# Decoder block on eight cores: score work ahead of gate and merge work on three engines, pooling differences one slot later, h2 stores ahead of x1 stores

## The edit

VectorE: in a gate slot `score_max` of this slot stands ahead of `merge` of the slot before; the four pooling differences stand in slots 1, 2, 4, 7 where they stood in 0, 1, 3, 6; `mlp_norm` of blocks 2 and 3 of the tile before stands in slots 0 and 2 (before: 2 and 5); the pre-norm of block 3 moves from the end of the w_out stage to gate slot 1, and the other pre-norms behind the residual. ScalarE: the first gate's eviction stands behind `exps`. GpSimd: window sums stand behind `prob_norm`. SyncE: h2 stores, residual loads and transposed loads stand ahead of the x1 and h stores. No operation is added or removed.

```diff
@@ sync_program
             if t >= 1:
+                if t < LAST:
+                    store_h2(t - 1, 2)
+                    load_res(t, 0)
+                if t + 2 < NT:
+                    norm_back(t + 2, 2)
                 store_x1(t - 1, 3)
-                store_h2(t - 1, 2)
-                if t < LAST:
-                    load_res(t, 0)
+                if t == LAST:
+                    store_h2(t - 1, 2)
+                if t + 2 < NT:
+                    norm_out(t + 2, 3)
...
             for b in range(1, 4):
-                if 0 <= t and t + 3 < NT:
-                    norm_out(t + 3, b - 1)
+                if 0 <= t < LAST - 1 and b >= 2:
+                    store_h2(t, b - 2)
+                    load_res(t, b)
+                if 0 <= t and t + 3 < NT and b >= 2:
+                    norm_back(t + 3, b - 2)
                 if t >= 0:
                     store_x1(t, b - 1)
                 if 0 <= t and t + 3 < NT:
-                    norm_back(t + 3, b - 1)
+                    norm_out(t + 3, b - 1)
...
@@ scalar_program
-                if t >= 0:
-                    gate(t, fo, 0)
                 if t == 0:
                     fuse(fo)
                 if 0 < a < NT and fo > 0:
                     exps(a, fo)
                 if t >= 0:
+                    gate(t, fo, 0)
                     gate(t, fo, 1)
@@ vector_program
             for fo in range(8):
+                if a < NT and (t >= 0 or fo > 0):
+                    score_max(a, fo)
                 if t >= 0 and fo > 0:
                     merge(t, fo - 1)
-                if a < NT and (t >= 0 or fo > 0):
-                    score_max(a, fo)
...
-                if 0 < a < NT and fo > 0 and fo in DIFF_AT:
+                if 0 < a < NT and fo in DIFF_AT:
                     pool_diff(a, DIFF_AT[fo])
-                if fo == 2 and 0 < t < LAST:
-                    mlp_norm(t - 1, 2)
-                if t == 0 and fo in NORMS_2:
-                    norm(2, NORMS_2[fo])
-                if fo == (5 if t < LAST else 1) and t > 0:
-                    mlp_norm(t - 1, 3)
                 if 0 < a < NT:
                     denominators(a, fo)
                 if fo == 0 and 0 < t < LAST:
+                    mlp_norm(t - 1, 2)
                     residual(t - 1, 3)
-                if fo == 0 and 0 < a < NT:
-                    pool_diff(a, DIFF_AT[fo])
+                if fo == 1 and 0 < t <= NT - 3:
+                    norm(t + 2, 3)
+                if t == 0 and fo in NORMS_2:
+                    norm(2, NORMS_2[fo])
+                if fo == (2 if t < LAST else 1) and t > 0:
+                    mlp_norm(t - 1, 3)
...
             for b in range(4):
-                if 0 <= t < NT - 3 and b >= 1:
-                    norm(t + 3, b - 1)
+                if 0 <= t < LAST - 1 and b > 1:
+                    mlp_norm(t, b - 2)
...
-                if 0 <= t < LAST and b > 1:
+                if t == LAST - 1 and b > 1:
                     mlp_norm(t, b - 2)
-                if 0 <= t < NT - 3 and b == 3:
-                    norm(t + 3, 3)
+                if 0 <= t < NT - 3 and b >= 1:
+                    norm(t + 3, b - 1)
@@
-    DIFF_AT = {0: 0, 1: 1, 3: 2, 6: 3}
+    DIFF_AT = {1: 0, 2: 1, 4: 2, 7: 3}
@@ pool_program
+                if fo == 1 and t > 0:
+                    root(MLP, t - 1, 3, "x1sq", EPS)
                 if t >= 0 and fo > 0:
                     merge(t, fo - 1)
-                if 0 < a < NT:
-                    for gi, st in WIN_AT.get(fo, ()):
-                        window(a, gi, st)
                 if t == 0 and fo in SQUARES_2:
                     root(PRE, 2, SQUARES_2[fo], "presq", EPS)
                 if a < NT and (t >= 0 or fo > 0):
                     prob_norm(a, fo)
+                if 0 < a < NT:
+                    for gi, st in WIN_AT.get(fo, ()):
+                        window(a, gi, st)
...
-                if fo == 1 and t > 0:
-                    root(MLP, t - 1, 3, "x1sq", EPS)
```

More of the change, by code:

```diff
@@ L417, in sync_program @@
                 if 0 <= t and t + 3 < NT:
-                    norm_back(t + 3, b - 1)
+                    norm_out(t + 3, b - 1)
                 if t == LAST:
                     store_h2(t, b - 1)
-                if 0 <= t < LAST and b >= 2:
+                if t == LAST - 1 and b >= 2:
                     store_h2(t, b - 2)
[L423 to L426, removed]
+                    load_res(t + 1, b - 2)
+                if t == LAST and b >= 2:
+                    load_res(t, b)
         sp.wait_ge(*ge("wo_mm", LAST, 3))
```

## The computation

```python
h = rmsnorm(x, g_mix_pre);  u_pool, q, k, v, gates = split(h @ w_in + b_in)
y_pool = multiscale_pool(u_pool)              # window means of 2, 4, 8, 16 minus u, then w_pool
y_attn = sliding_window_sink_attention(q, k, v)   # blocks of 128, window 128, 8 heads, 2 kv heads
g = sigmoid(gates)
merged = g_pool * (y_pool @ w_branch_pool) + g_attn * (y_attn @ w_branch_attn)
x = x + rmsnorm(merged @ w_out, g_mix_post)
h2 = rmsnorm(x, g_mlp_pre)
x = x + rmsnorm(square(relu(h2 @ w_up)) @ w_down, g_mlp_post)   # d_ff 4096
```

## Where the time went without the edit

| | us |
|---|---|
| three timed runs | 1638.96, 1639.97, 1653.09 |
| median | 1639.97 |
| the profiled execution, its own time | 1635.75 |
| its span in the profile | 1634.7 |
| PE busy in it | 1563.3 (96%) |
| DVE, ACT, POOL busy | 689.7, 547.8, 536.5 |

### Its profile

One profiled execution on the slowest core, in us unless ns is written; L12 is line 12 of the kernel. 1 busy time (PEld: TensorE's weight loads), 2 busy tenths in 40 slices (PEclk: granted clock), 3 DMA queues, 4 the chain that ended last, 5 costly groups with the idle time before them and its releaser, 6 DMA issues.

```text
span 1634.7 us, 25227 instructions; the slowest of 8 cores (1630.1 to 1634.7 us)
## 1 busy us (share of the span) xinstructions
PE 1563.3 (96%) x7928; PEld 719.5 (44%) x7928; DVE 689.7 (42%) x1113; ACT 547.8 (34%) x1334; POOL 536.5 (33%) x688
## 2 busy tenths in 40 slices
PE   3679999999999999999999999999999999999998
PEld 1334444444444444444444444444444444444443
DVE  4447565757665756635304124033042231330321
ACT  3346454555454545424203113022031130220320
POOL 2456565767675757421020020110200201102001
PEclk9879999999999999999999999999999999999999
DMA  8396566665665644476522020120220111301101
GB/s 187 89 168 137 140 137 163 142 161 137 149 161 131 140 85 123 161 236 224 147 78 52 27 92 12 52 77 1 78 52 18 73 39 39 91 1 54 50 1 65
DMA packets 103009, 162.23 MB, mean 99 GB/s; under 512 B 64096, under 2 KB 64096, under 8 KB 101856
## 3 DMA queue, kind: packets, MB, share of 16 engines
q1 hardware_dynamic: 100128, 132.81, 27.4%
q0 software_dynamic: 2752, 27.79, 10.4%
HBM read 125.45 MB, written 65.01 MB: 117 GB/s over the span
## 4 chain that ended last, share of the span: by engine, by line
PE 82%; DMA 4%; issue 4%; POOL 4%; DVE 3%; SPq 2%; ACT 1%; DVEq 0%; POOLq 0%; ACTq 0%
PE ps L686 14%; PE pb L581 9%; PE pa L706 7%; PE pt L686 7%; PE pv L686 7%; PE pa L707 7%; PE pb L706 6%; PE pb L707 6%; PE pa L596 5%; DMA xres<-x 3%; PE pb L489 3%; PE pa L610 2%; PE pa L611 2%; PE ps L518 2%; POOL ptmp L1190 2%
## 5 line engine op out<-in xcount | busy, mean ns | idle before, releaser
L1153 POOL TENSOR_SCALAR stats<-stats 128x1 f32<-128x1 f32 x127 | 34.3, 270 | 801.0 <-ACT tmp L884 691.0
L1124 DVE TENSOR_TENSOR act<-rl 128x512 bf16<-128x512 f32 x256 | 190.4, 749 | 220.6 <-ACT rl L869 219.7
L581 PE MATMUL pb<-hT,wmix 128*128 128x512 bf16 x1024 | 241.2, 380 | 0.3 <-DVE up L964 0.3
L686 PE MATMUL ps<-h2T,wup 128*128 128x512 bf16 x1024 | 231.5, 379 | 0.0
L706 PE MATMUL pa<-wdn,act 128*128 128x512 bf16 x512 | 194.0, 379 | 0.0
L707 PE MATMUL pa<-wdn,act 128*128 128x512 bf16 x512 | 194.0, 379 | 0.0
L706 PE MATMUL pb<-wdn,act 128*128 128x512 bf16 x480 | 181.9, 379 | 0.0
L707 PE MATMUL pb<-wdn,act 128*128 128x512 bf16 x480 | 181.9, 379 | 0.0
L686 PEld LDWEIGHTS ps<-h2T,wup 128*128 128x128 bf16 x1024 | 100.2, 98 | 120.8
L581 PEld LDWEIGHTS pb<-hT,wmix 128*128 128x128 bf16 x1024 | 93.1, 98 | 106.6 <-issue 12.1
L869 ACT ACTIVATE rl<-ps 128x512 f32<-128x512 f32 x128 | 76.4, 597 | 138.9 <-PE ps L686 136.3
(11 more groups left out here) (177 smaller groups left out, 2188.9 us busy)
## 6 DMA issues: line engine op xcount, KB each, us to landing
xres<-x SPq DMA_DIRECT2D x34, 512.0 KB, 5.4
xb<-x_d SPq DMA_DIRECT2D x32, 512.0 KB, 3.2
y<-xb SPq DMA_DIRECT2D x31, 512.0 KB, 2.6
xin<-x SPq DMA_DIRECT2D x30, 512.0 KB, 4.9
x_d<-xres SPq DMA_DIRECT2D x30, 512.0 KB, 3.2
h_d<-h2b SPq DMA_DIRECT2D x32, 256.0 KB, 3.0
s_wup<-w_up POOLq DMA_DIRECT2D x16, 512.0 KB, 7.1
s_wdn<-w_down POOLq DMA_DIRECT2D x16, 512.0 KB, 5.9
```

The lines of the kernel that those rows point to most:

```text
L581: m = pe.matmul(bank[2 + i], lhsT=wmix[:, fo, c0:c0 + 128], rhs=hT[:, t % 3, k, :], start=k == 0, stop=k == 7)
L686: m = pe.matmul(bank[4 + j % 4], lhsT=wup[:, j, k, :], rhs=h2T[:, t % 2, k, :], start=k == 0, stop=k == 7)
L1124: ve.tensor_tensor(out=act[:, j, :], in0=r, in1=r, op=ALU.mult).then_inc(*inc("act", t, j))
```

## Expected

The prediction took TensorE to bound the kernel, with 12.5 us of waits as the ceiling. It summed 1640 - 7 (shorter gate-stage waits) + 5 (new `fuse` wait in pass 0) = 1638 us, range 1630 to 1645 us.

## On the chip

New time over old: 0.9975, so close to no change.

| | before | after |
|---|---|---|
| timed runs | 20 | 20 |
| median, us | 1639.84 | 1635.1 |
| span of the profiled execution, us | 1634.7 | 1635.3 |

The ratio of after to before is 0.9975, with a 95% interval of 0.9963 to 0.9986: faster by 0.25%, some 4 us. In a few executions of any kernel the cores of one die show a lower granted clock and the time is longer (1873.94 us once, before); all ratios leave these out.

The account below looks back on a forecast made before the run.

Parts of the forecast that it names:

- TensorE bounds the kernel, and 12.5 us of named waits are the ceiling: Gate-stage starts, mostly passes 1 to 5: waits for exponentials 4.4 us, `pn` 3.2, masked transposes 2.5, post gain 2.4; ceiling 0.8%.
- 7 of the 12.5 us are won: Gate-stage starts: the change shortens these waits, but slots 1 and 2 get a norm each, so some wait stays; 7 us won.
- The gain comes from VectorE: one norm less ahead of the first slot brings `score_max` and the post gain forward: Gate slot 0: VectorE enters with one pre-norm less, bringing both forward; part of the 7 us, no size of its own.
- The score chain no longer queues behind merges and a pooling difference: Gate slots 1 and 2: score chain freed from two merges and a pooling difference; part of the 7 us.
- `fuse` waits 0.7 us in each of seven slots of pass 0, 5 us: Pass 0: the merge half freeing the pool-branch bank stands behind `score_max`; bank free some 0.7 us late, seven slots, 5 us.
- The w_out stage has nothing to give: The w_out stage: TensorE busy 39.88 of 40 us, so no gain was expected there.
- In the other passes the delay of the merge is hidden: Passes other than 0: the bank is wanted only after both gates, so the later merge costs nothing.

## Looking back

### Why the prediction was right in its time, and where its reasons failed

The forecast was 1638 us, no change that matters, in a range of 1630 to 1645; the median is 1635.1, 0.25% faster. It was a gain on TensorE's waits at the starts of the gate stages, less a new wait of `fuse` in pass 0.

**The main cause.** TensorE's named waits in the gate stages of passes 1 to 5 fell from 11.3 us (core 7, the slowest before) to 1.8 (the same core after), and that took two parts of the change together.

The first part is on VectorE and SyncE: residual loads that come in time, and norms and pooling differences in other places. The kernel with this part alone, the order within the gate slots being the old one on VectorE, ScalarE and GpSimd, took 1639.9 us, as before the change. TensorE's wait for the exponentials fell from 4.4 to 1.2 us between 190 and 620 us, those for the post gain (2.4) and the masked transposes (1.5) vanished, but the wait for the normalised probabilities (`pn`) grew from 3.0 to 8.3 us: GpSimd's window sums now waited for VectorE's later pooling differences, and `pn` stood behind them.

The second part is GpSimd's order, `pn` ahead of the window sums. With it and ScalarE's new order added, and VectorE's slot order still old, the kernel took 1626.5 us, and the wait for `pn` was 0.7 us. With GpSimd's order alone put back in the changed kernel, the time went from 1635.1 us to 1659.7 and TensorE's wait for `pn` from 1.8 to 18.2 us; with ScalarE's alone put back it went to 1636.5. So the gain isn't there without GpSimd's order. It mostly takes away a delay that the rest of the change brings, and not one of the kernel before, where `pn` started 0.2 us after its last input in seven of eight slots. That the moved differences bring the delay is read from the traces. Two things were not tried: GpSimd's order alone in the kernel before, and the pooling differences alone in their old places.

In the changed kernel the gate stages of passes 1 to 5 take 49.0 to 50.5 us on all eight cores; before, they took 50.0 to 52.6. On core 3 that is 10.4 us less in all, and most of it is paid back: 6.0 us by VectorE's new slot order, which makes `fuse`, the product that folds the pooling weights in pass 0, wait for the bank that the merge frees, and 2.6 us by longer w_out stages. So the kernel gained only 0.25%.

Point by point:

- *TensorE bounds the kernel, and 12.5 us of named waits are the ceiling.* Right. On core 3 the gate stages 1 to 5 add up to 257.2 us before and 246.8 after, 10.4 us less.
- *7 of the 12.5 us are won.* Too low by some 3 us for that core; the eight cores gained 8.0 to 11.6.
- *The gain comes from VectorE: one norm less ahead of the first slot brings `score_max` and the post gain forward.* In line with the runs, but not shown by itself: with the norms, the differences and SyncE's order changed, the waits for the exponentials and the post gain fell from 6.8 to 1.2 us together. How much of it the residual loads did, for which VectorE had waited 17.3 us, was not separated.
- *The score chain no longer queues behind merges and a pooling difference.* This step failed. With the merges back ahead of the score maximum on VectorE, everything else changed, the stages stayed short (48.9 us) and the kernel took 1626.5 us, the fastest of all.
- *The forecast has no term for GpSimd.* This was missed. Its window sums need the differences of VectorE, so with the differences one slot later they hold up `pn`, unless `pn` stands ahead of them. With GpSimd's order put back, the changed kernel took 24.6 us more.
- *`fuse` waits 0.7 us in each of seven slots of pass 0, 5 us.* Right: seven waits, 5.3 us together. With the old order in pass 0 alone the stage fell from 58.1 to 51.6 us and the time to 1629.0.
- *The w_out stage has nothing to give.* True, though the stretch it was read from holds the end of a gate stage too. But the stage could lose, and this was missed: on core 3 the w_out stages of passes 0 to 4 grew from 33.1 to 33.3 us to 33.7 to 33.8, 2.6 us together. `post_gain`, which frees the banks, now stands behind a norm that waits for GpSimd. Moving it ahead took that wait away, but brought no gain in time; waits for input loads were larger in that run (17.5 us on one core), and whether they ate the gain is not shown.
- *The loads were left out of the sum.* VectorE waited 17.3 us for residual loads before and not at all after; ScalarE waited for no input load before and 3.2 to 13.1 us after. With SyncE's new order alone the gate stages of the old kernel fell to 50.2 us, but the w_out stages grew and the kernel was 1.4% slower; with SyncE's old order in the changed kernel it was 2.4% slower than before the change. SyncE's order has to be changed together with that of the engines it serves.
- *In the other passes the delay of the merge is hidden.* Nearly: 49.1 us against 48.9 without it.

The forecast summed to -2 us (-7 and +5). Measured on core 3, the same sum is -10.4 (gate stages 1 to 5), +6.0 (pass 0) and +2.6 (w_out stages), -1.8 us in all. That the totals agree so well is luck: 3.4 us more were won than forecast, and 2.6 us were lost where no loss was forecast. The timed runs say about -4, as the time is that of the slowest core: the mean core gained about 2 us, and the slowest one was 4.3 us above it before and 1.9 after. Before, the cores waited 9.1 to 18.3 us for residual loads, and those that waited longer mostly had longer gate stages; after, none waits for them and the gate stages are alike.

The Trainium skill, page "PSUM — Partial Sum Buffer", section "Engine vs sequencer instructions", says that the queues of ScalarE, VectorE and GpSimd are strict first in, first out. The traces agree: with GpSimd's old order in the changed kernel, `pn` started 3.3 us after its last input was there, behind window sums that had waited for VectorE.

### What to carry to other kernels

When a change reorders several in-order queues, ask for each consumer which engine wrote its input last and what stands ahead of that write in that engine's own queue: here the gain needed one swap on GpSimd, one on VectorE cost 8.6 us, and one on ScalarE gave nothing clear of noise. Swaps don't add up: undone alone, GpSimd's cost 24.6 us, but undone with the other two only 4.8. Moving a buffer-freeing operation back is a cost of its own, and must be checked in the one pass that needs the buffer early. Ask too whose input the moved work writes: pooling differences moved back one slot delayed `pn` on another engine. Store and load order must follow the order of the engines that feed the stores: SyncE's new order alone, and the others' new order without it, were both slower than no change (1.4% and 2.4%).

### What the runs showed of the hardware

**The granted clock fell after short waits on some cores.** In the changed kernel, on three of the eight cores and on none before, the w_out stage of pass 6 took 15.9 us instead of 14.2. Core 4's timeline of PE and its windows (us, busy of PE, PEld, DVE, ACT, POOL, then the clock, DMA share, GB/s):

```profile
671.84 0.38 PE L564 MATMUL pt<-ident,pn 128*128 128x128 bf16 x4 [0.58 <-POOL pn L1211]
673.31 0.30 PE L576 MATMUL pv<-ptp,vb 128*64 128x256 bf16 x2 [1.08 <-DVE ptc L950]
...
675.75 0.63 PE L618 MATMUL pb<-wout,merged 128*128 128x512 bf16 x1
...
678.15 0.38 PE L619 MATMUL pb<-wout,merged 128*128 128x512 bf16 x1
```

```profile
674.00:676.00 2.00, 2.00 (x7) 0.71 (x5) 0.00 (x0) 0.18 (x1) 0.00 (x0) 0.53 0.00 0
676.00:678.00 2.00, 1.95 (x6) 0.76 (x6) 0.00 (x0) 0.00 (x0) 0.00 (x0) 0.61 0.03 8
678.00:680.00 2.00, 2.00 (x11) 0.92 (x10) 0.00 (x0) 0.89 (x1) 0.00 (x0) 1.00 0.00 0
```

Waits of 0.58 and 1.08 us were followed by some 4 us near 1.2 GHz instead of 2.4, with matmuls of 0.63 us for 0.38; that cost 1.7 us. The other five cores had the same two waits in this pass (0.58 or 0.59, and 1.08 us) and stayed at 2.4 GHz, as core 3 here, whose two waits ended at 671.56 and 673.02 us:

```profile
674.00:676.00 2.00, 2.00 (x11) 0.92 (x10) 0.00 (x0) 0.00 (x0) 0.00 (x0) 1.00 0.03 8
```

With GpSimd's order put back, the wait of 2.69 us for `pn` was followed by a window at 0.50. So a wait can cost more than its own length, and whether it does differed between cores with equal waits.

**Short operations of GpSimd take longer beside VectorE operations with two SBUF inputs.** The same two rope products of GpSimd (L1171, L1173), in two blocks of one w_out stage of the changed kernel, core 4, with what VectorE did at that time:

```profile
260.37 0.35 POOL L1171 TENSOR_TENSOR ropeb<-qkrot,nsin 128x80 f32<-128x80 f32 x1
260.69 0.35 POOL L1173 TENSOR_TENSOR ropeb<-qkrot,sint 128x80 f32<-128x80 f32 x1
...
269.01 1.35 POOL L1171 TENSOR_TENSOR ropeb<-qkrot,nsin 128x80 f32<-128x80 f32 x1
270.32 1.33 POOL L1173 TENSOR_TENSOR ropeb<-qkrot,sint 128x80 f32<-128x80 f32 x1
```

```profile
260.23 0.41 DVE L948 TENSOR_TENSOR ptp<-pt,maskp 128x512 bf16<-128x512 bf16 x1
...
268.87 1.28 DVE L977 SCALAR_TENSOR_TENSOR xres<-gt,stats,xres 128x1024 f32<-128x1024 f32 x1
270.06 1.38 DVE L909 SCALAR_TENSOR_TENSOR htok<-xin,stats,gpre 128x1024 bf16<-128x1024 f32 x1
```

Beside VectorE operations that read one input from PSUM they take 0.35 us, beside residual and norm, which read both from SBUF, 1.33 to 1.35. The Trainium skill, page "GPSIMD Engine Reference", section "Specifications", states that GpSimd shares its SBUF interfaces with VectorE and contends with VectorE instructions that have two SBUF inputs. These rows agree. How much of the stage lengths this makes was not measured.
